# Weights rounded at most six events ahead of their use, instead of three weights ahead

**Profile.** The page is one execution under the profiler, slowest core; times in us unless marked ns, Lnnn a source line. Parts: engine busy times, 40 slices in busy tenths (PEclk is TensorE's granted clock), DMA queues, the critical chain, the costliest instruction groups (busy, mean ns, idle before and its releaser), DMA issues.

```text
span 3347.3 us, 48143 instructions
## 1 busy us (share of the span) xinstructions
PE 3071.9 (92%) x19536; PEld 2393.8 (72%) x19536; DVE 1526.9 (46%) x2264; ACT 1221.6 (36%) x1966; POOL 1237.8 (37%) x701
## 2 busy tenths in 40 slices
PE   6997898898998889999999999999999989999997
PEld 4775565676766667877777777787777767788875
DVE  5845643443443451465465553435545554222233
ACT  3112114533433463334344345343434433322232
POOL 5812312132323324434344332434434432344432
PEclk9878789899999999999999999999999989899998
DMA  4334333222212344322222244332222222323231
GB/s 152 115 120 108 94 89 108 95 70 89 70 63 76 122 163 159 110 85 83 68 85 77 74 158 137 134 105 89 73 82 87 80 68 90 118 95 101 89 107 57
DMA packets 158030, 330.01 MB, mean 99 GB/s; under 512 B 34961, under 2 KB 74065, under 8 KB 157809
## 3 DMA queue, kind: packets, MB, share of 16 engines
q1 hardware_dynamic: 104000, 237.86, 22.4%
q10 hardware_dynamic: 53808, 89.07, 7.7%
HBM read 281.89 MB, written 44.97 MB: 98 GB/s over the span
## 4 chain that ended last, share of the span: by engine, by line
PE 81%; DVE 12%; ACT 3%; DMA 1%; issue 1%; ACTq 1%; POOL 0%; DVEq 0%; POOLq 0%
PE ps L1947 34%; PE ps L1973 13%; PE ps L1985 12%; PE ps L1798 2%; PE ps L1709 2%; DVE acc_dense L2380 2%; PE ps L1679 1%; DVE ffh_lo L3060 1%; PE ps L2179 1%; PE ps L1719 1%; DVE turn L2380 1%; PE ps L1826 1%; DVE act_lo L2380 1%; PE ps L1812 1%; PE ps L1886 1%
## 5 line engine op out<-in xcount | busy, mean ns | idle before, releaser
L729 POOL TENSOR_TENSOR w_lo<-w_raw,w_hi 128x1024 fp32r<-128x1024 f32 x408 | 1000.6, 2462 | 1629.9 <-ACT w_hi L840 1626.0
L1947 PE MATMUL ps<-act_hi,w_hi 128*128 128x512 f32 x1696 | 699.7, 413 | 9.3 <-DVE act_lo L2380 5.5
L1947 PE MATMUL ps<-act_hi,w_lo 128*128 128x512 f32 x1696 | 670.3, 395 | 0.0
L1947 PE MATMUL ps<-act_lo,w_hi 128*128 128x512 f32 x1696 | 669.7, 395 | 0.0
L840 ACT ACTIVATE w_hi<-w_raw 128x1024 fp32r<-128x1024 f32 x375 | 387.2, 1051 | 134.8 <-DMA w_raw<-weights 76.7
L1947 PEld LDWEIGHTS ps<-act_hi,w_hi 128*128 128x128 f32 x1696 | 323.5, 191 | 97.6 <-issue 17.6
L1947 PEld LDWEIGHTS ps<-act_hi,w_lo 128*128 128x128 f32 x1696 | 322.9, 190 | 70.5
L1947 PEld LDWEIGHTS ps<-act_lo,w_hi 128*128 128x128 f32 x1696 | 323.9, 191 | 61.9 <-issue 1.7
L2380 DVE TENSOR_TENSOR acc_dense<-acc_dense,ps 128x512 f32<-128x512 f32 x352 | 242.0, 688 | 229.5 <-PE ps L1973 184.7
L1973 PE MATMUL ps<-w_hi,ffh_hi 128*128 128x512 f32 x704 | 296.9, 422 | 49.6 <-DVE acc_dense L2380 46.7
L1973 PE MATMUL ps<-w_hi,ffh_lo 128*128 128x512 f32 x704 | 283.5, 403 | 0.0
(11 more groups left out here) (380 smaller groups left out, 4369.3 us busy)
## 6 DMA issues: line engine op xcount, KB each, us to landing
w_raw<-weights SPq DMA_DIRECT2D x408, 512.0 KB, 3.5
rw<-rw_t ACTq DMA_DIRECT2D x24, 256.0 KB, 2.4
rw<-lora_t ACTq DMA_DIRECT2D x24, 256.0 KB, 2.0
row<-x ACTq DMA_DIRECT2D x8, 512.0 KB, 4.0
row_dense<-x ACTq DMA_DIRECT2D x8, 512.0 KB, 5.9
row_mix<-res ACTq DMA_DIRECT2D x8, 512.0 KB, 7.7
res<-row_mix ACTq DMA_DIRECT2D x8, 512.0 KB, 4.1
acc_dense<-res ACTq DMA_DIRECT2D x8, 512.0 KB, 5.6
```

What stands on the lines that cost most here:

```text
L729: pool.tensor_tensor(w_lo[:, s], raw, w_hi[:, s].bitcast(F32), SUB).then_inc(w_ready, 1)
L1947: mm = pe.matmul(out, ws[w][:, s, P * k:P * k + P], half_acts[h][a][:, k, :], start=(k, w, a) == (0, 0, 0), stop=(k, w, a) == (KT - 1, 1, 0))
```

**Old kernel.**

- median of 3 runs: 3337.91 us (3332.36 to 3349.15)
- profiled execution: 3349.15 us, span 3347.3 us
- TensorE busy: 3071.9 us (92%), 19536 matmuls
- VectorE busy: 1526.9 us (46%)
- ScalarE busy: 1221.6 us (36%)
- GpSimd busy: 1237.8 us (37%)
- chain that ended last: TensorE 81%, VectorE 12%, ScalarE 3%, DMA 1%
- bytes moved: 330.01 MB, mean 99 GB/s

**Task.**

```python
def reference(...):
    x = first_block(x, meta, pre_mix_g, w_in, ..., w_out, post_mix_g, pre_ffn_g, w_gate, w_up, w_down, post_ffn_g)
    return second_block(x, p_2, norm_mix_w_2, w_in_2, ..., norm_ple_w_2, w_ple_gate_2, w_ple_up_2, final_norm_w_2)

# within the blocks, the dense parts (second block)
        proj = (hn @ w_in[i]).astype(jnp.float32)
...
        x = x + mixed @ w_o[i]
        hf = rms_norm_2(x, norm_ffn_w[i])
        x = x + (jax.nn.silu(hf @ w_gate[i]) * (hf @ w_up[i])) @ w_down[i]
        hp = rms_norm_2(x, norm_ple_w[i])
        x = x + (p[i] @ w_ple_up[i]) * jax.nn.sigmoid(hp @ w_ple_gate[i])
```

**Patch.** Three things are changed in the schedule. The position up to which weights are split behind an event is now at most what starts within the next six events (`W_LOOK`), at least what starts in the next one, and between these it is still held to three units beyond those begun and to the slots that are free. For the slots, the ends up to two events back count, instead of three. The high parts of units 30 to 32 are made by ScalarE at the start of phase 1 and no longer by GpSimd ahead of it.

```diff
-    W_START, W_AHEAD, W_BEHIND = len(ORDER), 3, 4
-    EVENTS, ended, made_ready = {}, [W_START] * W_BEHIND, [W_START + W_AHEAD]
+    W_START, W_AHEAD, W_BEHIND, W_LOOK = len(ORDER), 3, 3, 6
+    EVENTS, begun, ended = {}, [], [W_START] * W_BEHIND
 
     def event(side, h, starts, ends):
 
         ORDER.extend((h, u) for u in starts)
-        assert len(ORDER) <= made_ready[-1]
+        begun.append(len(ORDER))
         ended.append(ended[-1] + len(ends))
-        made_ready.append(min(len(ORDER) + W_AHEAD, ended[-W_BEHIND] + SLOTS))
-        return side, made_ready[-1], ended[-1]
+        return side, len(begun) - 1
+
+    def weights_by(e):
+
+        soon = begun[min(e + W_LOOK, len(begun) - 1)]
+        return max(begun[min(e + 1, len(begun) - 1)], min(soon, begun[e] + W_AHEAD, ended[e + 1] + SLOTS))
...
+    EVENTS = {phase: [(side, weights_by(e), ended[e + W_BEHIND]) for side, e in events] for phase, events in EVENTS.items()}
...
-                if pos < W_START + W_AHEAD:
+                if pos < W_START:
                     pool.tensor_tensor(w_hi[:, s], raw, ones[:, 0:1].to_broadcast([P, 1024]), MUL).then_inc(w_hi_made, 1)
...
-        rounded = [W_START + W_AHEAD]
+        rounded = [W_START]
 
         def round_to(n):
 
             for pos in range(rounded[0], min(n, len(ORDER))):
                 s = pos % SLOTS
-                if pos == W_START + W_AHEAD:
-                    act.wait_ge(w_hi_made, pos)
                 act.wait_ge(w_landed[s], 16 * (pos // SLOTS + 1))
                 fn(w_hi[:, s], w_raw[:, s], ACT.Copy).then_inc(w_hi_made, 1)
                 rounded[0] = pos + 1
...
         for _ in gated:
             pass
+        act.wait_ge(w_ready, W_START)
+        round_to(W_START + W_AHEAD)
```

More of the change, by code:

```diff
@@ L569, in build @@
     assert ended[-1] == len(ORDER)
+    assert all(weights_by(e) <= ended[e + W_BEHIND] + SLOTS for e in range(len(begun)))
+    EVENTS = {phase: [(side, weights_by(e), ended[e + W_BEHIND]) for side, e in events] for phase, events in EVENTS.items()}
     AT = {key: pos for pos, key in enumerate(ORDER)}
```

**Forecast.** The prediction took TensorE, busy in 92% of the span, to bound the kernel. Gains of 4 + 2 + 10 = 16 us less 4 us for late weights gave 12 us faster, 3338 - 12 = 3326 us, between 3302 and 3348 us.

**After the run.** Run time went up by 0.80%.

The changed kernel took 3359.92 us (median of 6 runs, 3351.81 to 3362.67), the kernel before 3335.14 us over its 6 runs beside it. The ratio is 1.0080, with a 95% interval of 1.0058 to 1.0101: slower by some 25 us.

The account below looks back on a forecast made before the run.

Parts of the forecast that it names:

- 16 us of gain: ScalarE's stalls on weights not yet landed, taken off the chain: 4 + 2 + 10 = 16 us.
- 4 us of loss: In the RWKV stretches GpSimd, held by VectorE, makes low halves late: four weights of 1 us, 4 us.
- how much lead a weight has and how much it needs: Pure dense stretches: six events, about 8.2 us of TensorE, cover a rounding with its low half, 3.5 us; nothing waits.
- four late weights of 1 us: RWKV stretches: GpSimd does low halves only behind its waits for VectorE; charged 4 us.
- way to the other side: Low halves late behind most of GpSimd's 15 waits, about 2 us each: TensorE loses 30 us, gains 16; 3352 us.
- 4 us from the first norm of phase 1: At 597.7 us the norm waits for an unneeded weight, 5.29 us transfer, 1.06 us rounding; about 4 us come back.
- two roundings that stood ahead of the gate's activations: At 1081.2 us two roundings, 1.9 us, sit ahead of the gate's activations; counted as 2 us of gain.
- similar places: Other seams between products and norms: an estimated 2 us of gain each, in five of them 10 us.

**Why the prediction was wrong.**

The prediction said 3326 us, 12 us faster, from 16 us of gain less 4 us of loss. Measured were 3359.92 us against 3335.14 us, some 25 us slower, and outside its range of 3302 to 3348 us.

**The main cause is the limit of six events on how far ahead weights are rounded, in the two phases where GpSimd also works for the mixer.** With the limit lifted and all else of the change kept the kernel took 3328.34 us (ratio 0.9988, 0.9967 to 1.0009). With the limit in phases 2 and 3 alone it took 3362.65 us (1.0095), and in phases 1 and 4 alone 3330.09 us (0.9997). In the changed kernel TensorE waits 66.8 us in 31 places for low parts of weights, before it waited for them once, 0.3 us. With units 30 to 32 rounded by GpSimd as before and the limit kept it is 52.4 us and 3362.29 us; with the limit lifted as well there is no such wait over 0.3 us, and the time is 3335.27 us.

**The step that failed: how much lead a weight has and how much it needs.** The prediction set six events, 6 x 1.36 = 8.2 us, against 1.06 + 2.46 = 3.5 us for a rounding and its low part, and charged four late weights of 1 us, 4 us in all. Measured in the changed kernel's trace were 45.7 us of such waits in 20 places from phase 2 on, and that stretch was 27.6 us longer than before (1802.6 us against 1775.0 us, from the last gate activation of phase 1 to the first of phase 4). The sum holds where only dense events are: in phase 4 both traces run alike from the first gate activation on. In the mixer phases it leaves out the other work in GpSimd's order. At an RWKV step GpSimd waits for the transfer of `aa`, an input of the step, and then does seven products, 1492.94 to 1497.95 us in the changed kernel, 5.0 us, before it comes to a low part. 5.0 + 2.4 us take up nearly all of 8.2 us, and a second low part in the same place, another 2.4 us, goes beyond it. Of the 45.7 us, 25.0 us stand right behind such a block of products (seven waits of 1.9 to 5.9 us). Ahead of most of the others GpSimd had been idle and the roundings themselves came late: for the waits of 2.6 us at 2214.7 us and 4.3 us at 2850.8 us it had been idle for 21.0 and 16.8 us, and ScalarE got to the roundings only at 2211.0 and 2847.0 us. The share of each was read from the trace alone; no run took one of them away.

The prediction had a way to the other side: low parts late behind GpSimd's 15 waits for VectorE, 30 us lost and 3352 us. It gave slower by over 0.5% a chance of 0.13. Low parts did come late behind a wait of GpSimd, but it was another one. The waits for VectorE stayed as they were, and those for the transfer of `aa` doubled. The kernel before, then the changed kernel:

```profile
POOL off L741 <- DVE xt L2861: 69.1, 15, 16.2
POOL kk L741 <- DMA aa<-rw: 31.0, 10, 5.4
```

```profile
POOL off L747 <- DVE xt L2867: 70.4, 14, 13.7
POOL kk L747 <- DMA aa<-rw: 66.2, 13, 18.0
```

Nor was the new lead set against the old one. The lists of events give the old lead: before the change most units of phases 2 and 3 outside the projections were due to be rounded 12 to 25 events before their first use, most often 17 to 19; "three units ahead" is that much, since a unit starts only every four dense events and mixer events lie between them. The change cuts it to 6. In phases 1 and 4 the old lead was mostly 15 and 12 events, and there the cut to 6 costs nothing that can be measured. A limit of 12 everywhere costs nothing measurable either (3334.93 us, ratio 1.0001, 0.9980 to 1.0023). The prediction compared the new lead with the bare work alone.

The Trainium skill, "PSUM — Partial Sum Buffer", section "Engine vs sequencer instructions", says that the queues of ScalarE, VectorE and GpSimdE are "strict FIFO". The trace of the changed kernel agrees: two weights were rounded by 1492.8 us, and GpSimd began their low parts only at 1498.02 us, behind the seven products that stood ahead of them.

**The gain of 16 us did not come.** ScalarE's stalls on landed weights fell as said, from 76.7 us to 11.1 us. But the kernel without the limit has 75.8 us of them and took 3328.34 us, and the one with a limit of twelve has 30.3 us and took 3334.93 us: the stalls lie in slack.

The prediction took 4 us from the first norm of phase 1, where the chain shows a weight's transfer of 5.29 us. It came to 0.7 us. TensorE's waits for this norm, before and after:

```profile
610.39 1.97 PE L1927 MATMUL ps<-ident,xn_dense 128*128 128x128 f32 x8 [7.78 <-DVE xn_dense L2387]
615.74 1.97 PE L1927 MATMUL ps<-ident,xn_dense 128*128 128x128 f32 x8 [3.38 <-DVE xn_dense L2387]
```

```profile
597.34 1.97 PE L1933 MATMUL ps<-ident,xn_dense 128*128 128x128 f32 x8 [7.11 <-DVE xn_dense L2393]
602.69 1.97 PE L1933 MATMUL ps<-ident,xn_dense 128*128 128x128 f32 x8 [3.39 <-DVE xn_dense L2393]
```

Most of the 5.29 us, from 597.68 us on, ran while TensorE was still in the product's last matmuls, up to 601.73 us, and ScalarE itself stood only 2.71 us. In the changed kernel the rounding of 1.06 us still stands inside the norm, at 590.08 us. The attention activations around it agree: they moved from 12.4 us ahead of the kernel before to 13.1 us ahead.

It took 2 us more from two roundings that stood ahead of the gate's activations at 1081.2 us, and none of that came: in the changed kernel two roundings stand at the same place, at 1067.69 us for 1.99 us.

The five "similar places" of 2 us each were never rows of their own; they were counted from stalls that were long. Of the 18 stalls in the kernel before only the one of 2.71 us at this norm has its transfer on the chain that ended last.

**The start of phase 1.** The prediction named the three roundings moved to ScalarE but gave them no term in its sum. They do make a wait: ScalarE gets to them at 527.6 us and TensorE waits 11.7 us. With that wait and no limit the kernel took 3328.34 us, without it 3335.27 us, and the intervals overlap (0.9967 to 1.0009, and 0.9983 to 1.0020). TensorE without this wait stands 5.1 us for the transfer of the keys a little later, so part of it replaces another wait; the rest is below what these runs can tell.

**Counting the slots two events back** changes nothing that can be measured by itself: with all else put back the kernel took 3335.27 us, ratio 1.0001 (0.9983 to 1.0020).

**What to carry to other kernels.**

Before a lead is shortened, count the old lead in the same unit as the new one, and set it against the longest block that stands in the in-order queue of the slowest helper, its waits for transfers too, and not against the bare work of one item. An engine that idles for most of the time can still be late: here GpSimd is busy in 36% of the span, and what counts is that it does its work in the idle time ahead of a block and not behind it. A stall of an engine off the chain is no gain to be had, however long. Where the chain does go through it, price it by how much longer the bottleneck engine idles for it, and not by its own length: a transfer of 5.29 us on the chain was worth 0.7 us here, as TensorE still had work through most of it.

**What the runs showed of the hardware.**

After TensorE had been idle for 5.9 us its granted clock was lower for a while. The stretches 2291 to 2297, 2297 to 2300, 2300 to 2305 and 2305 to 2320 us of the changed kernel (busy us of each engine, then the granted clock, where 1.00 is 2.4 GHz and 0.50 is 1.2 GHz):

```profile
2291.00:2297.00 6.00, 0.50 (x3) 0.08 (x1) 5.25 (x5) 0.00 (x0) 5.61 (x6) 0.90 0.53 175
2297.00:2300.00 3.00, 2.60 (x6) 2.17 (x7) 0.54 (x1) 1.67 (x4) 2.77 (x2) 0.50 0.00 0
2300.00:2305.00 5.00, 5.00 (x18) 4.02 (x18) 0.85 (x2) 0.69 (x2) 0.00 (x0) 0.74 0.00 0
2305.00:2320.00 15.00, 13.90 (x150) 11.07 (x149) 10.05 (x16) 6.79 (x11) 7.37 (x8) 1.00 0.24 77
```

The matmuls right behind the wait start 0.43 us apart (2297.96 to 2298.39 us), against 0.23 us ahead of it, so the wait costs more than its 5.9 us: six matmuls at 0.2 us more are 1.2 us, and the clock is not back in the next 5 us (0.74). Over the whole span the clock was 0.948 before and 0.950 after, so it does not explain the result.
